# Inverse norms of the keys: from whole arrays on ScalarE to 128x16 numbers on VectorE

### What does this kernel compute?

```
kk = _to_heads(k * k_k)                                    # (B, S, 8, 64)
kk = kk / jnp.maximum(jnp.linalg.norm(kk, axis=-1, keepdims=True), NORM_EPS)
...
# each step of the scan, per head:
sa = jnp.einsum('bhvk,bhk->bhv', state, kk_t)
state = (state * w_t[:, :, None, :]
         - sa[..., None] * (kk_t * a_t)[:, :, None, :]
         + v_t[..., None] * k_t[:, :, None, :])
```

### What does the change do?

The sums over a head's channels are now made with the squares as the stationary side and a 128x2 matrix `pick` as the moving one, so that tokens lie on the partitions and all sums of a segment are 128x16 numbers. VectorE floors them, takes a first guess of the inverse root from the bits of the number and makes three Newton steps, each operation waiting for the one before. PE spreads the result back over 64 partitions a head: the broadcast number is stationary and the identity moves. The keys are multiplied straight from the bank. `removal` and the signal `ready` move from slot 13 of a segment to slot 12.

```diff
-                if i == NORM_AT + 3:
-                    act.wait_ge(floored, 2 * s + 2)
-                    sq = norm_of(s)
-                    own.link(nc.scalar.activation(sq, sq, ACT.Ln))
-                    nc.scalar.activation(sq, sq, ACT.Exp, scale=-0.5).then_inc(unit_done, 1)
...
+            def inverse_root(s):
+                dve.wait_ge(sm_done, small_index(s, 0, "norm") + 1)
+                n2, y, t = (a[:, :, :, :].rearrange("p t h e -> p (t h e)") for a in (norm2, unit, step))
+                own.link(nc.vector.tensor_scalar(n2, small[:, 0:4 * HP], NORM_EPS ** 2, None, ALU.max))
+                nc.vector.sem_inc(sm_read, 1)
+                own.link(nc.vector.tensor_scalar(y.bitcast(I32), n2.bitcast(I32), -0.5, float(ROOT_SEED), ALU.mult, ALU.add))
+                for n in range(3):
+                    own.link(nc.vector.tensor_tensor(t, y, y, ALU.mult))
+                    own.link(nc.vector.tensor_tensor(t, t, n2, ALU.mult))
+                    own.link(nc.vector.tensor_scalar(t, t, -0.5, 1.5, ALU.mult, ALU.add))
+                    ins = nc.vector.tensor_tensor(y, y, t, ALU.mult)
+                    if n < 2:
+                        own.link(ins)
+                ins.then_inc(rooted, 1)
...
+                if i == NORM_AT:
+                    inverse_root(s)
                 if i in (NORM_AT + 1, NORM_AT + 2):
                     q = i - NORM_AT - 1
-                    m = small_index(s, q, "norm")
-                    dve.wait_ge(sm_done, m + 1)
-                    own.link(nc.vector.tensor_scalar(flat(norm_of(s)[:, 2 * q:2 * q + 2, :]), small[:, :], NORM_EPS ** 2, None,
-                                                     ALU.max))
-                    nc.vector.sem_inc(sm_read, 1)
-                    nc.vector.sem_inc(floored, 1)
+                    dve.wait_ge(sm_done, small_index(s, 1 + q, "norm") + 1)
+                    for h in (2 * q, 2 * q + 1):
+                        ins = nc.vector.scalar_tensor_tensor(
+                            out=dest(F_KK, s)[:, h, :], in0=K[:, h, :], scalar=chan[:, h * NPC + K_K:h * NPC + K_K + 1],
+                            in1=small[:, OWN * (h % 2):OWN * (h % 2) + OWN], op0=ALU.mult, op1=ALU.mult)
+                    ins.then_inc(sm_read, 1)
...
-                if i == NORM_AT + 4:
-                    dve.wait_ge(unit_done, s + 1)
+                if i == READY_AT:
                     dve.wait_ge(shifted, n + NS)
-                    for h in range(HP):
-                        ins = nc.vector.scalar_tensor_tensor(
-                            out=dest(F_KK, s)[:, h, :], in0=K[:, h, :], scalar=chan[:, h * NPC + K_K:h * NPC + K_K + 1],
-                            in1=norm_of(s)[:, h, :], op0=ALU.mult, op1=ALU.mult)
-                    ins.then_inc(k_used, 1)
-                    dve.wait_ge(k_used, s + 1)
+                    dve.wait_ge(sm_read, small_index(s, 2, "norm") + 1)
+                    nc.vector.sem_inc(k_used, 1)
                     removal(s)
                     nc.vector.sem_inc(ready, 1)
...
-            def norms(s, n):
-                m = small_index(s, n, "norm")
-                after(pe, sm_read, m)
-                pe.wait_ge(sq_done, HP * s + 2 * n + 2)
-                for q in range(2):
-                    ins = nc.tensor.matmul(small[:, OWN * q:OWN * q + OWN], ones[:, :], norm_of(s)[:, 2 * n + q, :], start=True, stop=True)
+            def norms(s):
+                after(pe, sm_read, small_index(s, 0, "norm"))
+                after(pe, rooted, s)
+                pe.wait_ge(sq_done, HP * s + HP)
+                for t in range(OWN // P):
+                    for h in range(HP):
+                        at = 2 * (HP * t + h)
+                        ins = nc.tensor.matmul(small[:, at:at + 2], norm_of(s)[:, h, P * t:P * t + P], pick[:, :], start=True, stop=True)
+                ins.then_inc(sm_done, 1)
+
+            def units(s, q):
+                pe.wait_ge(sm_read, small_index(s, 1 + q, "norm"))
+                pe.wait_ge(rooted, s + 1)
+                for h in (2 * q, 2 * q + 1):
+                    for t in range(OWN // P):
+                        at = OWN * (h % 2) + P * t
+                        for e, hs in enumerate(HEADS):
+                            ins = nc.tensor.matmul(small[hs, at:at + P], unit[:, t, h, e:e + 1].broadcast_to((P, C)), idn[:, :],
+                                                   start=True, stop=True)
                 ins.then_inc(sm_done, 1)
...
-                    if i in (NORM_AT, NORM_AT + 1):
-                        norms(s, i - NORM_AT)
+                    if i == NORM_AT:
+                        norms(s)
+                    if i in (NORM_AT + 1, NORM_AT + 2):
+                        units(s, i - NORM_AT - 1)
```

More of the change, by code:

```diff
@@ L18 @@
 F16 = mybir.dt.float16
+I32 = mybir.dt.int32
 ALU = mybir.AluOpType
@@ L41 @@
 NORM_EPS = 1e-12
+ROOT_SEED = 0x5F3759DF
 WS = 64.0
@@ L323, in phase_far @@
         sg, rate = rooms
+        pick = sc.sb("pick", [P, 2])
+        norm2, unit, step = (sc.sb(n, [P, 2, HP, 2]) for n in ("norm2", "unit", "step"))
         flags = sc.sb("flags", [P, 2, FAR])
@@ L335, in phase_far @@
             "proj_done raw_full raw_free shifted xwa_hi_done xwa_lo_done")
-        k_used, sg_done, kd_mixed, sq_done, floored, unit_done, sm_done, sm_read, ready = sc.sems(
-            "k_used sg_done kd_mixed sq_done floored unit_done sm_done sm_read ready")
+        k_used, sg_done, kd_mixed, sq_done, rooted, sm_done, sm_read, ready = sc.sems(
+            "k_used sg_done kd_mixed sq_done rooted sm_done sm_read ready")
         exps, decayed_done, raised_done = sc.sems("exps decayed raised")
@@ L344, in phase_far @@
         consts = [(ones, "ones"), (keep, "keep"), (idn, "ident"), (ids, "idents"), (mA, "maskA_far"),
-                  (mL, "maskL_far"), (mF, "maskF_far"), (flags, "flags")]
+                  (mL, "maskL_far"), (mF, "maskF_far"), (flags, "flags"),
+                  (pick, "pick")]
         whole = lambda t: t[tuple(slice(None) for _ in t.shape)]
@@ L364, in small_index @@
             if one == FAR + 1:
-                return 6 * NSEG + n
-            return 6 * one + (n if kind == "lora" else 4 + n)
+                return 7 * NSEG + n
+            return 7 * one + (n if kind == "lora" else 4 + n)
         LORA_AT, NORM_AT, BACK_AT = 5, 9, 13
+        READY_AT = 12
         LAST_SLOT = {s: 13 if s < FAR else 18 for s in range(NSEG)}
@@ L2241, in layout @@
     L["maskF"] = np.ascontiguousarray(L["maskL"][:, ::-1, 0]).astype(np.float16)
+    L["pick"] = np.kron(np.eye(2, dtype=np.float32), np.ones((C, 1), np.float32))
     L["keep"] = np.ascontiguousarray(np.broadcast_to((np.arange(HP * OWN) % C != 0).astype(np.float16), (P, HP * OWN)))
```

### What does the profiler show before the change?

The page is one execution under the profiler, slowest core; times in us unless marked ns, Lnnn a source line. Parts: engine busy times, 40 slices in busy tenths (PEclk is TensorE's granted clock), DMA queues, the critical chain, the costliest instruction groups (busy, mean ns, idle before and its releaser), DMA issues. The chain is left out here.

```text
span 998.6 us, 34758 instructions; the slowest of 8 cores (991.1 to 998.6 us)
## 1 busy us (share of the span) xinstructions
PE 864.0 (87%) x15768; PEld 704.5 (71%) x15768; DVE 574.0 (57%) x892; ACT 532.0 (53%) x978; POOL 1.3 (0%) x14
## 2 busy tenths in 40 slices
PE   2549989989989989989899886799887779999996
PEld 2547867868878778778788765678776447777774
DVE  4955646456475375465564654666563656665654
ACT  6746565465564565555564653356333755444442
POOL 0000000000000000000000000000000000000000
PEclk9779998999999999999999978799998979999999
DMA  8981010010010010000000200630020738555531
GB/s 266 313 252 50 32 55 3 3 56 3 3 55 4 3 56 3 21 38 3 13 3 3 88 2 2 203 109 25 2 88 3 221 116 317 191 190 202 215 111 43
DMA packets 20098, 84.04 MB, mean 84 GB/s; under 512 B 3136, under 2 KB 3776, under 8 KB 15600
## 3 DMA queue, kind: packets, MB, share of 16 engines
q1 hardware_dynamic: 19952, 81.82, 24.5%
HBM read 74.42 MB, written 7.39 MB: 82 GB/s over the span
## 5 line engine op out<-in xcount | busy, mean ns | idle before, releaser
L859 PE MATMUL far_proj<-all_hT,far_w_hi 128*128 128x258 f16 x1216 | 216.0, 279 | 12.7 <-DVE far_w_lo L785 9.6
L438 ACT ACTIVATE far_GV<-far_pg 128x512 f16<-128x512 f32 x154 | 84.2, 594 | 177.7 <-PE far_pg L277 177.7
L859 PE MATMUL far_proj<-all_hT,far_w_lo 128*128 128x258 f16 x608 | 168.4, 277 | 0.1
L859 PEld LDWEIGHTS far_proj<-all_hT,far_w_hi 128*128 128x128 f16 x1216 | 110.5, 99 | 35.3 <-DVE far_w_lo L785 9.8
L770 DVE TENSOR_TENSOR far_X<-far_pg,far_maskL 128x512 f16<-128x512 f32 x70 | 48.3, 690 | 114.6 <-PE far_pg L277 114.5
L859 PEld LDWEIGHTS far_proj<-all_hT,far_w_lo 128*128 128x128 f16 x608 | 59.6, 98 | 9.9
L253 PE MATMUL n_t<-n_ident,n_xn 128*128 128x128 f32 (+1 forms) x136 | 24.6, 363 | 29.3 <-DVE n_xn L223 15.8
L277 PEld LDWEIGHTS far_pg<-far_GV,far_Nh 64*64 64x64 f16 x1344 | 36.4, 112 | 16.1 <-issue 12.4
L1201 ACT ACTIVATE own_GV<-own_pg 128x512 f16<-128x512 f32 x44 | 24.1, 594 | 44.1 <-PE own_pg L277 44.1
L2062 ACT ACTIVATE ffn_sig<-ffn_g 128x256 f32<-128x256 f32 x22 | 8.4, 384 | 72.2 <-PE ffn_u L2126 72.2
L277 PE MATMUL far_pg<-far_GV,far_Nh 64*64 64x64 f16 x1344 | 44.4, 198 | 2.9 <-ACT far_GV L438 2.9
(11 more groups left out here) (323 smaller groups left out, 2327.4 us busy)
## 6 DMA issues: line engine op xcount, KB each, us to landing
all_arrays<-w_in SPq DMA_DIRECT2D x23, 512.0 KB, 6.0
n_x<-x SPq DMA_DIRECT2D x16, 512.0 KB, 7.0
all_ffn_st_gu<-w_gu SPq DMA_DIRECT2D x8, 1024.0 KB, 5.0
all_arrays<-w_gu SPq DMA_DIRECT2D x7, 1024.0 KB, 5.0
ffn_st_gu<-w_gu SPq DMA_DIRECT2D x7, 1024.0 KB, 5.1
s_hT<-n_hT SPq DMA_DIRECT2D x6, 1032.0 KB, 9.3
all_hT<-s_hT SPq DMA_DIRECT2D x6, 1032.0 KB, 7.2
all_ffn_st_d<-w_down SPq DMA_DIRECT2D x8, 512.0 KB, 5.7
```

What stands on the lines that cost most here:

```text
L438: nc.scalar.activation(dst, src, ACT.Copy, scale=scale).then_inc(sem, 1)
L859: ins = nc.tensor.matmul(proj[n % 2][:, 0:SEGW], w[:, place, k, :], hT[s % 2][:, h, k, :], start=(k == 0 and t == 0), stop=(k == KT - 1 an ...
```

### How fast was the old version?

| what | value |
|---|---|
| time, median of 3 runs | 1001.64 us (1001.63 to 1003.42) |
| the profiled execution's own time | 1000.33 us |
| span of its slowest core | 998.6 us (cores 991.1 to 998.6) |
| PE busy | 864.0 us (87%) |
| VectorE (DVE) busy | 574.0 us (57%) |
| ScalarE (ACT) busy | 532.0 us (53%) |
| stretch 200 to 320 us | PE 109.86, DVE 69.14, ACT 69.28 of 120.00 us, granted clock 0.99 |
| stretch 440 to 560 us | PE 113.50, DVE 64.83, ACT 67.33 of 120.00 us, granted clock 1.00 |

### Faster or slower?

The kernel now needs 2.1% more time.

The changed kernel took 1023.8 us (1023.77 and 1023.86), 1.0211 times the kernel before, with a 95% interval of 1.0186 to 1.0236: about 21 us slower. On a second chip it was 1.0219 times (1.0180 to 1.0257). In some executions, whatever the kernel, the cores of one die show a lower clock and the time is some per cent longer (1042.4 and 1054.0 us here); such runs, and such cores in a profile, are left out of all numbers.

A forecast was written before the change was run, and what follows sets the result against it. PE was taken to bound the far stage. Per segment, 2.5 to 4.9 us more matmuls, less 1.5 and 0.6, plus up to 0.5, gave 0.4 to 3.3; eight made 3 to 26, leaning low: 1009 us, range 998 to 1020.

The forecast's parts named there:

- Its sum for eight segments: Far stage: matmul growth less waits and slower clock, plus VectorE's delay, 0.4 to 3.3 us a segment, 3 to 26 in eight.
- the lower half: Of the 3 to 26 us more for eight segments, the lower part was favoured because the weight loads overlap.
- the work taken off ScalarE is worth nothing: Far stage: two table loads of 1.28 us and two passes of 1.06 us a segment leave ScalarE, given nothing.
- PE's wait for VectorE to floor the first sums falls away, 1.5 us a segment: Between PE's two groups of sums: the wait leaves the path, 12.3 us in eight segments, 1.5 us each.
- PE's own matmuls grow by 2.5 to 4.9 us a segment: Slots 9 to 11, uncovered by projections: sums and spreading take 4.8 to 7.2 us where 2.3 stood.
- the favourable case of the forecast: Spreading on PE: the two halves of the columns run side by side, about 2.4 us a segment against up to 4.8.
- VectorE's chain of 14 operations delays a level by up to 0.5 us: Beside the scores on PE: the chained operations take 2.8 us and delay the next level by up to 0.5 us.
- all eight segments cost the same: Every segment was given the same 0.4 to 3.3 us more, multiplied by eight to 3 to 26 us.
- the new matmuls fill slower clock and waits, 0.6 us to the good: In each segment: new matmuls fill waits for ScalarE and slower clock, some 0.6 us less.

### Why was the prediction wrong?

The prediction was 1009 us, within 998 to 1020; the measured time was 1023.8. It had the direction right and the size wrong. Its sum for eight segments ran from 3 to 26 us, so the 22 us measured lie inside the sum; the forecast leaned to the lower half, because the weight loads overlap, and its range stopped at 18. The lean was right for the matmuls that it was about. The time came from two things that the sum did not hold, so that its upper end reaches 22 us is luck. Of the 23.4 us that the mean span of the cores grew in the profiled executions, 7.6 us lie in the one segment whose keys are prepared ahead of the scan, and 11.1 us in the seven prepared beside it. The main cause is twofold. The new norm is a round in series, sums on PE, 14 chained operations on VectorE, spreading on PE, products on VectorE, and ahead of the scan PE has nothing else to do in it: from the first sum to the next projection that segment took 9.99 us where it took 3.32. And in the scan TensorE's clock goes to half behind the sums with a moving side of two columns: with nothing changed but that side, from 2 to 128 columns, the scan went from 482.7 to 476.7 us (471.6 before the change), its time at half clock from 38.0 to 11.9 us, and the kernel from 1.0211 to 1.0155 times the kernel before (each against runs of its own chip).

- **That the work taken off ScalarE is worth nothing: right.** With two table loads and one of the two passes taken out of the kernel before, and nothing else, it took 0.999 times its time (0.9971 to 1.0008). The kernel before loads a table for Ln and another for Exp in every segment, 16 loads of 1.28 us. The Trainium skill, on the page "ScalarE: Activation LUTs", section "Table sets: the hidden batching unit", has both functions in one set, so that one load would do. This case's trace shows two a segment, and it decides.
- **That PE's wait for VectorE to floor the first sums falls away, 1.5 us a segment: right.** The wait is gone from the trace, and the gap between the two levels around it fell from 5.1 to 3.9 us.
- **That PE's own matmuls grow by 2.5 to 4.9 us a segment: too much.** At full clock the sums take 1.95 us and the spreading twice 1.09 us, 4.1 us where 2.3 stood: 1.9 more. The entries of the spreading start in pairs, 0.007 us apart within a pair and 0.11 us from pair to pair, which is two side by side, the favourable case of the forecast. The Trainium skill, page "TensorE: Matmul & The Clock Gate", section "Why this matters for your kernels", says that outputs placed at different starting partitions of PSUM land in separate column groups and run together. The trace agrees. Cutting the spreading from 32 entries a segment to 2 single-pass ones took 3.3 us off the scan and 2.5 us off the segment ahead of it.
- **That VectorE's chain of 14 operations delays a level by up to 0.5 us: nearly right in the scan, wrong ahead of it.** In the scan PE's wait at the level behind it grew from 0.88 to 1.52 us. Ahead of the scan PE stood idle for 3.19 us. Without the Newton steps that stretch was 2.9 us shorter, and the scan 2.4 us in seven segments.
- **That all eight segments cost the same: the first step that failed.** The first segment is prepared before there is a scan to hide behind. The sum gave it 0.4 to 3.3 us; it cost 7.6. PE idled 3.19 us for the chain and 0.96 us for the first products, and both groups of the spreading ran at half clock, 1.98 us each for the 1.09 they take at full clock.
- **That the new matmuls fill slower clock and waits, 0.6 us to the good: the second step that failed, wrong in sign.** No row had given that term. From the level ahead of the sums to the first level of the next step, a segment that runs wholly at full clock is 1.2 us longer (22.2 to 23.4), inside the forecast of 0.4 to 3.3. But 29 of 40 middle segments were at half clock for 3.4 or 6.8 us after the change, against 6 of 40 before, and took 0.5 to 2.5 us more than one at full clock. From 4 to 8 us after the level ahead of the sums the clock was at half in 57 to 69% of the time with the two-column sums, and in 0 to 3% with 128-column ones. The Trainium skill, page "TensorE: Matmul & The Clock Gate", section "What's actually happening", has a hardware block set the clock by how busy PE has recently been. The busy time in the profile does not tell the two cases apart: PE counts as busy for 1.95 us in the two-column sums and for 2.05 us in the others, and it was busy 3.13 of 4.00 us in a window with a granted clock of 0.53. What it is in the two-column sums that brings the clock down is not shown.

Moving the spreading behind other work and splitting the chain did not save the change: 1.0168 times with two-column sums, 1.0143 with wide ones. No run brought the cost of the round itself to zero, and with the clock at half for less time than in the kernel before (11.9 against 21.3 us) the scan was still 5.1 us longer. The wide sums did little ahead of the scan (50.7 to 49.7 us): there the wait for the chain, 3.19 us, is in the path itself, and the clock fell behind it even so. The remaining 4.8 us of the 23.4, 2.2 ahead of the first decay matmul and 2.6 behind the scan, are not settled. One more constant is loaded, which holds the queue of SyncE for 0.43 us; no run isolated it, nor what lies behind the scan.

### What carries over to other kernels?

Price a changed piece of a software pipeline in every place where it stands, above all in the prologue, where a dependent round from engine to engine is paid in full: count its idle times there, not its busy times. When a change turns wide matmuls into ones that stream a few columns, read the granted clock behind them; a wider moving side of repeated columns cost 0.10 us a segment here and gave back 6 us over the scan. And take a duration for pricing only from a stretch whose clock you have looked at: the same 16 entries took 1.98 us ahead of the scan and 1.09 us in it.

### What did the runs show of the hardware that was not expected?

- The granted clock fell with no wait in between, on five of eight cores of the kernel with the work placed elsewhere: after 16 entries with two moving columns (1.95 us, following 0.93 us of idleness) PE ran projections at 0.38 us a pair, and within 1.2 us of their start at 0.64 us. With 128 moving columns in the same place it fell on no core before PE's next wait.
- 16 float32 entries with 128x128 weights took 1.95 us with 2 moving columns and 2.05 us with 128. Weight loads were busy for 1.86 of the 1.95 us, so the streaming is almost wholly covered by them.
- The wide sums lowered the half-clock time of the scan to 11.9 us, below the 21.3 us of the kernel before, which had its own falls of the clock (27% of the time from 10 to 12 us after the level; its wait for the flooring ends about 8.5 us after it). That the wait brings them on is not shown.
- 14 chained VectorE operations of 128x16 numbers, 0.17 us each, start 0.21 us apart (0.32 for the first pair). A copy of 128x8 numbers takes the same 0.17 us, so at this size the time hardly depends on the width.
